# RWKV recurrence: the fifth Y interleaved with the first z, the state per head, the pair blocks by kind, and the last level on 32x32 blocks

## Chip, cores and metric

One core of a Trainium2 chip runs the whole program. Its engines are TensorE (PE, with its weight loads as PEld), VectorE (DVE), ScalarE (ACT), GpSimd (POOL) and SyncE (SP, which issues the DMAs). The metric is the device time of one execution in microseconds; lower is better.

## The reference, cut to what matters

The program is a stack of two blocks on one sequence of 256 tokens of width 1024. Only the RWKV-7 recurrence in the second block's first layer is touched here. It has 16 heads of 64:

```
def wkv7(r, w, k, v, a, b):
    # S_t = S_{t-1} diag(w_t) + (S_{t-1} a_t) b_t^T + v_t k_t^T ;  y_t = S_t r_t
    s0 = zeros(B, H, N, N)                      # H = 16, N = 64
    def step(S, inp):
        r_t, w_t, k_t, v_t, a_t, b_t = inp
        sa = einsum('bhvk,bhk->bhv', S, a_t)
        S = S * w_t[:, :, None, :] + sa[..., None] * b_t[:, :, None, :] \
              + v_t[..., None] * k_t[:, :, None, :]
        return S, einsum('bhvk,bhk->bhv', S, r_t)
    _, ys = lax.scan(step, s0, xs)              # over 256 tokens
```

It is called as `wkv7(r, decay, k_mod, v, -kk, kk * a)`. Before it come six token-shifted mixes and their projections, after it a group norm per head, a gate and an output product; all of those stay as they are.

## The kernel before

The kernel replaces the token-by-token scan by two tiles of 128 tokens. Within a tile and a head the recurrence becomes a triangular system: a strictly triangular 128x128 matrix of products of a and b rows, whose inverse is applied to a right-hand side. The inverse is built for the two diagonal halves of 64 x 64, by doubling: level n joins blocks of 2^n to blocks of 2^(n+1), in two products, z = M X, and then X z and Y z. There are five levels (0 to 4); the last needs only Y, the transposed inverse.

A **unit** (`place`, line 2730 on) is four heads of one token tile: `UNITS` = 8, units 0 to 3 the first tile (t = 0), units 4 to 7 the second. Units alternate between two streams s, each with four PSUM banks: two halves of `acc`, one of `gp`, one of `tp` (`stream_banks`). Two units are always under way: while the newer goes through levels 0 to 2, the older does levels 3 and 4 and then its solution and output. All matmuls here are plain fp32, in two passes each.

The steps of a unit, in order, each with the method that issues it on TensorE and the one that takes its result:

- `pe_columns` (2763): 8 transposes of 128x128 into `gp` and `tp`; `act_columns` copies them to `fm` (two copies of a 512-column bank).
- `pe_pairs` (2779): 8 matmuls of 256 columns fill all four banks; bank m holds head m, and in it two blocks for the system and its output product against u (a = 0) and two against v (a = 1). `dve_masks` (3064) multiplies each bank by the triangular mask `upper` into `mt`, four operations.
- `pe_a_mat` (2797): the transposed system; `dve_first_x` and `dve_first_y` write level 0 into X and Y.
- `pe_z` (2810) for n = 0 to 4: 8 matmuls of 64x64 that use the two off-diagonal quadrants of the array (rows 0 to 63 with columns 64 to 127, and the other way); `act_z` copies half of the columns. `pe_xy` (2823): 8 matmuls for X on the off-diagonal quadrants and 8 for Y on the diagonal ones, issued alternately; for n = 4 the 8 for Y alone. `dve_x` and `dve_y` write them back under a mask.
- `pe_rhs` (2842), taken by `act_rhs`; `pe_u_first`, `pe_carry`, `pe_u_second`, taken by `act_u`, `dve_carry` and `act_u`.
- `pe_y` (2882): for t = 0 first the state, two outer products of 128x128 for each pair of heads, of which `dve_state` keeps the two 64x64 blocks on the diagonal by the mask `pair`; then the output y, for t = 1 with the state's part; `act_y` takes it.

The order on each engine is written out by hand: `pe_core` (2923), `act_core` (3021), `dve_core` (3135). In the body of the loop (lines 2938 to 2957, u the newer and u - 1 the older unit) TensorE's order is

```
pairs(u); z(u-1,3); rhs(u-1); a_mat(u); xy(u-1,3); z(u,0); z(u-1,4); xy(u,0); xy(u-1,4);
z(u,1); u_first(u-1); xy(u,1); carry(u-1); z(u,2); columns(u+1); u_second(u-1); xy(u,2); y(u-1)
```

DVE and ACT do other work in the same loop where it fits: splits of the output weights (`split_hi`, `split_lo`), the bonus weights (`dve_weigh`), and from unit 5 on the group norm of the first tile. POOL has only the group norm's power in it (`pool_gn`). Engines are tied by counting semaphores: each `then_inc` is waited for with `wait_ge`.

Of the kernel before, what the change touches and what calls it, by code (L numbers as in the profile page):

```python
# [22 lines left out]
ALU = mybir.AluOpType  # L23
# [3 lines left out]
P = 128  # L27
# [47 lines left out]
HALF = P // 2  # L75
COLUMN_TILES = (slice(0, HALF), slice(HALF, P))
# [100 lines left out]
def build(nc, a, out):  # L177
    with ExitStack() as ctx:
# [2005 lines left out]
        class TimeMix:  # L2184
# [13 lines left out]
            def __init__(self):  # L2198
# [16 lines left out]
                self.cols, self.pairs, self.masked, self.a_mat = sem(n + "cols"), sem(n + "pairs"), sem(n + "masked"), sem(n + "a_mat")  # L2215
                self.identity, self.first_x, self.first_y = sem(n + "identity"), sem(n + "first_x"), sem(n + "first_y")
# [562 lines left out]
            def pe_pairs(self, T, u):  # L2779

                s, i, t, g = self.place(u)
                fm = self.fm[i % 2][s]
                T.e.wait_ge(self.cols, 2 * (u + 1))
                if i:
                    T.e.wait_ge(self.state_done, min(u - 1, self.GROUPS))
                for j in range(2):
                    if i and j:
                        T.e.wait_ge(self.y_done, u - 1)
                    for a in range(2):
                        for e in range(2):  # L2790
                            part = slice(e * HD, (e + 1) * HD)
                            mm = T.e.matmul(self.stream_banks(s)[2 * j + e][:, 256 * a:256 * a + 256], fm[part, j, 2 + a, :],
                                            fm[part, j, 0:2, :].rearrange("p a s -> p (a s)"), start=True, stop=True)
                            if a:
                                mm.then_inc(*T.one(self.pairs))

            def pe_a_mat(self, T, u):
# [3 lines left out]
                T.e.wait_ge(self.masked, 4 * u + 2)  # L2801
# [8 lines left out]
            def pe_z(self, T, u, n):  # L2810

                s, i, t, g = self.place(u)
                if n == 0:
                    T.e.wait_ge(self.masked, 4 * u + 4)
                    T.e.wait_ge(self.first_x, u + 1)
                else:
                    T.e.wait_ge(self.x_done[s], (LEVELS - 1) * i + n)
                for m in range(4):
                    for at, there in self.crossed():
                        mm = T.e.matmul(gp[there, s, m * HALF:(m + 1) * HALF], self.mt[s][at, m, 0, there], self.x_inv[s][at, m, :], start=True, stop=True)  # L2820
                mm.then_inc(*T.one(self.z[s]))

            def pe_xy(self, T, u, n):
# [7 lines left out]
                for m in range(4):  # L2831
                    at_m = slice(m * HALF, (m + 1) * HALF)
                    if n < LEVELS - 1:
                        for at, there in self.crossed():
                            mm = T.e.matmul(acc[at, s, 512:1024][:, at_m], self.y_inv[s][there, m, :], self.z_buf[s][there, m, :], start=True, stop=True)  # L2835
                        if m == 3:
                            mm.then_inc(*T.one(self.x[s]))
# [43 lines left out]

            def pe_y(self, T, u):
# [3 lines left out]
                if t == 0:  # L2886
                    for j in range(2):
                        dst = acc[:, s, j * P:(j + 1) * P]
                        T.e.matmul(dst, self.pair_rows(5, t, g, j), self.pair_rows(6, t, g, j), start=True, stop=False)
                        mm = T.e.matmul(dst, self.pair_rows(2, t, g, j), self.u_buf[s][:, 2 * j:2 * j + 2, :].rearrange("p m d -> p (m d)"),  # L2890
# [1082 lines left out]
```

## Time and profile before

| what | value |
| --- | --- |
| median of 3 runs | 1389.24 us (1388.77 to 1389.26) |
| profiled execution | 1388.9 us, of which its span is 1387.0 us |
| PE busy | 1362.2 us, 98% of the span |
| DVE, ACT, POOL busy | 847.1, 692.9, 38.0 us |
| granted TensorE clock | 1.000 over the span |
| the loop of `pe_core` (units 1 to 7) | 792.6 to 891.3 us from the span's start |

The span runs from the first to the last instruction. In the timeline a row is a run of like instructions on one engine: start, time to the end of the last, engine, line, what is written and read, rows x columns of the array for a matmul (64\*64), partitions x elements, and how many instructions; an fp32 matmul counts as two. In brackets stands how long the engine sat idle before it and what it waited for. A matmul's time covers its way through the array, so the starts of successive rows, not their lengths, tell how fast TensorE goes on.

### The profile page before, as it was taken

The numbers are of one execution on the slowest core, as the hardware profiler recorded it, in microseconds if no ns is written. First come the engines' busy times: TensorE is split into PE (matmuls) and PEld (weight loads), VectorE is DVE, ScalarE is ACT, GpSimd is POOL, SyncE is SP. The second block draws the span as 40 slices with busy tenths as digits, with TensorE's granted clock in tenths as the row PEclk, the third lists the DMA queues.
The fourth block names the chain that finished last, engine by engine and source line by source line (L and its number), as shares of the span: only waits on it lengthen the run. The fifth ranks groups of instructions, "written<-read, shape, count | busy, mean of one in ns | idle before, by whom it ended". The sixth has DMA issues, their size and how long they took to land.

```text
span 1387.0 us, 23781 instructions
## 1 busy us (share of the span) xinstructions
PE 1362.2 (98%) x8927; PEld 1118.1 (81%) x8927; DVE 847.1 (61%) x1227; ACT 692.9 (50%) x1112; POOL 38.0 (3%) x42
## 2 busy tenths in 40 slices
PE   9999999999999999999999999899999999999999
PEld 7888877778888878888787688778888887788887
DVE  5455568875755464445784777665555677565554
ACT  5444456675465464444553444235444566544443
POOL 0000000000000000000001000110000010000000
PEclk9999999999999999999999999999999999999999
DMA  8655546555444565555352101315555751265553
GB/s 286 224 181 181 182 145 201 165 193 199 160 162 156 149 205 195 194 195 191 115 197 76 62 4 34 112 47 168 184 193 182 226 174 54 84 212 187 183 190 106
DMA packets 145680, 220.25 MB, mean 159 GB/s; under 512 B 16776, under 2 KB 65310, under 8 KB 145472
## 3 DMA queue, kind: packets, MB, share of 16 engines
q1 hardware_dynamic: 145600, 219.14, 48.2%
q8 instruction: 56, 0.92, 0.3%
q14 instruction: 24, 0.20, 0.0%
HBM read 218.04 MB, written 1.05 MB: 158 GB/s over the span
## 4 chain that ended last, share of the span: by engine, by line
PE 90%; DVE 5%; ACT 3%; issue 1%; POOL 1%; DMA 0%; SPq 0%; DVEq 0%; ACTq 0%; POOLq 0%
PE acc L291 12%; PE gp L291 12%; PE acc L293 12%; PE acc L292 12%; PE gp L293 12%; PE gp L292 12%; PE gp L2820 2%; PE tp L969 1%; PE acc L2835 1%; DVE sb_w_lo L280 1%; PE acc L1314 1%; PE tp L291 1%; PE tp L293 1%; PE tp L292 1%; PE gp L1903 1%
## 5 line engine op out<-in xcount | busy, mean ns | idle before, releaser
L280 DVE TENSOR_TENSOR sb_w_lo<-sb_raw,sb_w_hi 128x1024 fp32r<-128x1024 f32 (+1 forms) x380 | 451.6, 1215 | 205.4 <-ACT sb_w_hi L264 203.6
L264 ACT ACTIVATE sb_w_hi<-sb_raw 128x1024 fp32r<-128x1024 f32 (+1 forms) x380 | 387.9, 1053 | 208.1 <-PE acc L293 106.1
L291 PE MATMUL gp<-sb_w_hi,sb_xa_hi 128*128 128x512 f32 (+1 forms) x752 | 298.4, 397 | 2.5 <-DVE sb_w_lo L280 1.1
L293 PE MATMUL gp<-sb_w_lo,sb_xa_hi 128*128 128x512 f32 (+1 forms) x752 | 291.7, 388 | 0.0
L292 PE MATMUL gp<-sb_w_hi,sb_xa_lo 128*128 128x512 f32 (+1 forms) x752 | 291.2, 387 | 0.0
L291 PEld LDWEIGHTS gp<-sb_w_hi,sb_xa_hi 128*128 128x128 f32 x752 | 141.3, 188 | 34.8 <-DVE sb_w_lo L280 3.7
L293 PEld LDWEIGHTS gp<-sb_w_lo,sb_xa_hi 128*128 128x128 f32 x752 | 141.2, 188 | 29.6
L292 PEld LDWEIGHTS gp<-sb_w_hi,sb_xa_lo 128*128 128x128 f32 x752 | 141.5, 188 | 27.2 <-issue 0.5
L291 PE MATMUL acc<-sb_w_hi,sb_mid_hi 128*128 128x512 f32 x400 | 156.2, 390 | 0.0
L293 PE MATMUL acc<-sb_w_lo,sb_mid_hi 128*128 128x512 f32 x400 | 155.8, 389 | 0.0
L292 PE MATMUL acc<-sb_w_hi,sb_mid_lo 128*128 128x512 f32 x400 | 155.6, 389 | 0.0
L820 DVE SCALAR_TENSOR_TENSOR sb_arena<-gp,sb_stat,sb_arena 128x256 f32<-128x256 f32 x44 | 19.6, 481 | 134.9 <-ACT sb_arena L797 134.9
L291 PE MATMUL acc<-sb_w_hi,sb_xa_hi 128*128 128x512 f32 (+1 forms) x240 | 94.8, 395 | 1.6 <-DVE sb_xa_lo L492 1.6
L797 ACT ACTIVATE sb_arena<-gp,sb_stat 128x256 f32<-128x256 f32 x44 | 18.9, 470 | 148.4 <-PE gp L293 148.4
L293 PE MATMUL acc<-sb_w_lo,sb_xa_hi 128*128 128x512 f32 (+1 forms) x240 | 91.9, 383 | 0.0
L292 PE MATMUL acc<-sb_w_hi,sb_xa_lo 128*128 128x512 f32 (+1 forms) x240 | 91.7, 382 | 0.0
L293 PEld LDWEIGHTS acc<-sb_w_lo,sb_mid_hi 128*128 128x128 f32 x400 | 75.1, 188 | 15.6
L292 PEld LDWEIGHTS acc<-sb_w_hi,sb_mid_lo 128*128 128x128 f32 x400 | 75.1, 188 | 15.4
L291 PEld LDWEIGHTS acc<-sb_w_hi,sb_mid_hi 128*128 128x128 f32 x400 | 75.1, 188 | 15.4
L291 PEld LDWEIGHTS acc<-sb_w_hi,sb_xa_hi 128*128 128x128 f32 x240 | 45.1, 188 | 12.1 <-issue 3.4
L293 PEld LDWEIGHTS acc<-sb_w_lo,sb_xa_hi 128*128 128x128 f32 x240 | 45.1, 188 | 9.1
L291 PE MATMUL acc<-sb_w_hi,sb_xb_hi 128*128 128x512 f32 x128 | 51.7, 404 | 0.6 <-DVE sb_xb_lo L3758 0.5
(420 smaller groups left out, 1746.2 us busy)
## 6 DMA issues: line engine op xcount, KB each, us to landing
sb_raw<-in_ffn_w SPq DMA_DIRECT2D x264, 256.0 KB, 4.3
sb_raw<-in_mlp_w SPq DMA_DIRECT2D x256, 256.0 KB, 2.9
sb_raw<-in_w_in SPq DMA_DIRECT2D x72, 256.0 KB, 3.2
sb_raw<-in_a_w_rkv SPq DMA_DIRECT2D x48, 256.0 KB, 4.0
sb_raw<-in_xattn_w_kv SPq DMA_DIRECT2D x32, 256.0 KB, 3.7
sb_raw<-in_w_out SPq DMA_DIRECT2D x16, 256.0 KB, 3.1
sb_raw<-in_xattn_w_q SPq DMA_DIRECT2D x16, 256.0 KB, 3.1
sb_raw<-in_xattn_w_o SPq DMA_DIRECT2D x16, 256.0 KB, 2.9
```

The lines of the kernel that those rows point to most:

```text
L264: A.e.activation(w_hi[:, s, :, 0:n], raw[:, r, :, 0:n], ACT.Copy).then_inc(hi_done, 1)
L280: V.e.tensor_tensor(w_lo[:, s, :, 0:n], raw[:, r, :, 0:n], w_hi[:, s, :, 0:n].bitcast(F32), ALU.subtract).then_inc(lo_done, 1)
L291: e.matmul(dst, xh, wh, start=start, stop=False)
L292: e.matmul(dst, xl, wh, start=False, stop=False)
L293: return e.matmul(dst, xh, wl, start=False, stop=stop)
L797: A.e.activation(self.silu[:, t, 0:256], gp[:, t, 0:256], ACT.Silu, scale=self.norm.st[:, t:t + 1]).then_inc(self.acted, 1)
L820: V.e.scalar_tensor_tensor(self.mid_rows[:, t, 0:256], gp[:, t, 256:512], self.norm.st[:, t:t + 1], self.silu[:, t, 0:256], ALU.mult, ALU. ...
L969: mm = T.e.transpose(tp[:, b, (2 * j + t) * P:(2 * j + t + 1) * P], self.mid_rows[:, t, at:at + P], ident)
L1314: mm = T.e.matmul(self.side(n)[:, j * self.KEYS[t]:(j + 1) * self.KEYS[t]], q, kk, start=True, stop=True)
L1903: mm = T.e.matmul(gp[:, head % 2, j * SEQ:(j + 1) * SEQ], rows(3)[:, c, head * XHD + j * P:head * XHD + (j + 1) * P], self.p_cols[:, c, he ...
L2820: mm = T.e.matmul(gp[there, s, m * HALF:(m + 1) * HALF], self.mt[s][at, m, 0, there], self.x_inv[s][at, m, :], start=True, stop=True)
L2835: mm = T.e.matmul(acc[at, s, 512:1024][:, at_m], self.y_inv[s][there, m, :], self.z_buf[s][there, m, :], start=True, stop=True)
```

## The change

Five things change, all inside the recurrence.

1. **Pair blocks by kind.** `pe_pairs` is called twice a unit, with a = 0 (the blocks against u) and a = 1 (those against v); each call fills two banks. DVE masks only the first two banks. ACT copies the other two unmasked (`act_rest`), and POOL multiplies the copies in place by the mask (`pool_rest`); `pe_rhs` waits for that.
2. **Fifth Y beside the first z.** `pe_xy(u-1, 4)` is gone from the loop. A new step `pe_z_beside(u)` issues, head by head, the two matmuls of z(u,0) and then the two of the older unit's last Y.
3. **Last level on 32x32 blocks.** z(·,4) and the last Y are done on the 32x32 blocks that the masks keep (`pe_z_last_head`, `pe_last_head`).
4. **State per head.** Eight matmuls of 64 columns, two heads on the two halves of the array's columns, replace the four 128x128 outer products; `s_buf` is cleared by POOL beforehand, and DVE writes the diagonal blocks alone.
5. **Order.** `pe_y` is split: `pe_y_first` holds the part of y that needs no u. The three hand-written orders are rearranged.

The diff, cut to its core:

```diff
+QUARTER = P // 4
...
+                self.pairs_rest, self.rest, self.rest_masked = Later(mix.relu_in, 8), Later(mix.relu, 8), Later(mix.masked, 2)
+                self.state_clear = Later(mix.scored, 16)
...
             def pool(self, G):
                 self.pool_rows(G)
-                for n in range(3):
+                G.e.wait_ge(self.rows_ready, NT)
+                G.e.memset(self.s_buf, 0.0).then_inc(*G.one(self.state_clear))
+                for u in range(self.UNITS):
+                    self.pool_rest(G, u)
+                    if u == self.UNITS - 2:
+                        self.pool_gn(G, 0)
+                for n in range(1, 3):
                     self.pool_gn(G, n)
...
-            def pe_pairs(self, T, u):
+            def pe_pairs(self, T, u, a):
...
                 for j in range(2):
...
+                    for e in range(2):
+                        part = slice(e * HD, (e + 1) * HD)
+                        mm = T.e.matmul(self.stream_banks(s)[2 * a + e][:, 256 * j:256 * j + 256], fm[part, j, 2 + a, :],
+                                        fm[part, j, 0:2, :].rearrange("p a s -> p (a s)"), start=True, stop=True)
+                        if j:
+                            mm.then_inc(*T.one(self.pairs_rest if a else self.pairs))
...
+            def pe_z_head(self, T, u, m):
+                s = u % 2
+                for at, there in self.crossed():
+                    mm = T.e.matmul(gp[there, s, m * HALF:(m + 1) * HALF], self.mt[s][at, m, 0, there], self.x_inv[s][at, m, :], start=True, stop=True)
+                return mm
+            def quarter(self, at, lower):
+                return slice(at.start + lower * QUARTER, at.start + (lower + 1) * QUARTER)
+            def pe_z_last_head(self, T, u, m):
+                s = u % 2
+                for at, there in self.crossed():
+                    top, bottom = self.quarter(at, 0), self.quarter(there, 1)
+                    mm = T.e.matmul(gp[bottom, s, m * HALF:m * HALF + QUARTER], self.mt[s][top, m, 0, bottom], self.x_inv[s][top, m, 0:QUARTER],
+                                    start=True, stop=True)
+                return mm
...
+            def pe_last_head(self, T, u, m):
+                s = u % 2
+                for at, there in self.crossed():
+                    top, bottom = self.quarter(there, 0), self.quarter(there, 1)
+                    mm = T.e.matmul(acc[top, s, m * HALF + QUARTER:(m + 1) * HALF], self.z_buf[s][bottom, m, 0:QUARTER],
+                                    self.y_inv[s][bottom, m, QUARTER:HALF], start=True, stop=True)
+                return mm
+            def pe_z_beside(self, T, u):
+                s, i, t, g = self.place(u - 1)
+                self.pe_z_waits(T, u, 0)
+                T.e.wait_ge(self.inv_y_done[s], LEVELS * i + LEVELS - 1)
+                T.e.wait_ge(self.z_done[s], LEVELS * i + LEVELS)
+                for m in range(4):
+                    first = self.pe_z_head(T, u, m)
+                    last = self.pe_last_head(T, u - 1, m)
+                    if m == 3:
+                        first.then_inc(*T.one(self.z[u % 2]))
+                        last.then_inc(*T.one(self.inv_y[s]))
...
             def pe_rhs(self, T, u):
+                T.e.wait_ge(*stage(self.rest_masked, 2 * u + 2))
...
             def pe_y(self, T, u):
+                if t == 0:
+                    for j in range(2):
+                        heads = [(2 * j + e, acc[at, s, (2 * j + e) * HD:(2 * j + e + 1) * HD]) for e, at in enumerate(COLUMN_TILES)]
+                        for m, dst in heads:
+                            T.e.matmul(dst, self.head_rows(5, t, g, m), self.head_rows(6, t, g, m), start=True, stop=False)
+                        for m, dst in heads:
+                            mm = T.e.matmul(dst, self.head_rows(2, t, g, m), self.u_buf[s][:, m, :], start=False, stop=True)
...
             def pe_core(self, T):
                 for u in range(1, self.UNITS):
-                    (the order quoted above)
+                    self.pe_z(T, u - 1, 3)
+                    self.pe_pairs(T, u, 0)
+                    self.pe_xy(T, u - 1, 3)
+                    self.pe_pairs(T, u, 1)
+                    self.pe_z(T, u - 1, 4)
+                    self.pe_a_mat(T, u)
+                    self.pe_rhs(T, u - 1)
+                    self.pe_z_beside(T, u)
+                    if u + 1 < self.UNITS:
+                        self.pe_columns(T, u + 1)
+                    self.pe_xy(T, u, 0)
+                    self.pe_u_first(T, u - 1)
+                    self.pe_z(T, u, 1)
+                    self.pe_carry(T, u - 1)
+                    self.pe_xy(T, u, 1)
+                    self.pe_u_second(T, u - 1)
+                    self.pe_z(T, u, 2)
+                    self.pe_y_first(T, u - 1)
                     self.pe_xy(T, u, 2)
                     self.pe_y(T, u - 1)
...
             def act_core(self, A):      (loop body, in its new order)
+                    z(u-1,3); rest(u,0); z(u-1,4); rhs(u-1); z(u,0); rest(u,1); columns(u+1); u(u-1,0); z(u,1); u(u-1,1); z(u,2); ...
+            def act_rest(self, A, u, e):
+                A.e.wait_ge(*stage(self.pairs_rest, 2 * u + e + 1))
+                A.e.activation(self.pair_blocks(s, 1, e), self.pair_bank(s, 1, e), ACT.Copy).then_inc(*A.one(self.rest))
+            def pool_rest(self, G, u):
+                G.e.wait_ge(self.first_y, 2 * (u + 1))
+                for e in range(2):
+                    G.e.wait_ge(*stage(self.rest, 2 * u + e + 1))
+                    r = self.pair_blocks(s, 1, e)
+                    G.e.tensor_tensor(r, r, const("upper").rearrange("p (j x) -> p j x", j=2), ALU.mult).then_inc(*G.one(self.rest_masked))
...
             def dve_core(self, V):      (loop body, in its new order)
+                    masks(u) x2; x(u-1,3); y(u-1,3); first_x(u); first_y(u); y(u-1,4); x(u,0); y(u,0); carry(u-1); x(u,1); y(u,1); ...
```

## Rows read from the trace of the kernel before

**Rows 1.** The page: TensorE's line of part 1, the granted clock of part 2.

```profile
PE 1362.2 (98%) x8927; PEld 1118.1 (81%) x8927; DVE 847.1 (61%) x1227; ACT 692.9 (50%) x1112; POOL 38.0 (3%) x42
...
PEclk9999999999999999999999999999999999999999
```

**Rows 2.** Busy time by stretch: units 3 to 7 of the loop; columns in the head.

```profile
core 0: us, PE busy (x) PEld busy (x) DVE busy (x) ACT busy (x) POOL busy (x), PEclk, DMA share, GB/s
...
820.57:834.51 13.94, 13.56 (x348) 11.89 (x344) 10.86 (x23) 6.63 (x15) 0.00 (x0) 1.00 0.01 3
834.51:848.74 14.23, 13.85 (x348) 12.07 (x344) 10.81 (x23) 5.68 (x14) 0.00 (x0) 1.00 0.01 3
848.74:862.46 13.72, 13.34 (x356) 11.79 (x352) 10.63 (x22) 4.74 (x13) 0.00 (x0) 1.00 0.25 80
862.46:876.19 13.73, 13.34 (x356) 11.79 (x352) 10.76 (x22) 5.68 (x14) 2.20 (x1) 1.00 0.01 4
876.19:891.30 15.11, 12.92 (x348) 11.27 (x344) 10.13 (x21) 2.91 (x9) 1.60 (x1) 1.00 0.75 254
```

**Rows 3.** Timeline of TensorE, unit 3: start, time, engine, line, instruction, shapes, count.

```profile
820.58 1.13 PE L2792 MATMUL acc<-sb_shade 64*128 64x256 f32 x8
...
822.50 0.68 PE L2820 MATMUL gp<-sb_arena 64*64 64x64 f32 x16
823.12 0.69 PE L2853 MATMUL tp<-sb_arena 128*64 128x64 f32 x16
823.73 0.46 PE L2806 MATMUL acc<-sb_shade 64*64 64x64 f32 x16
824.01 0.22 PE L2839 MATMUL acc<-sb_arena,sb_gain_b 64*64 64x64 f32 x1
...
824.91 0.68 PE L2820 MATMUL gp<-sb_shadow,sb_shade 64*64 64x64 f32 x16 [0.25 <-DVE sb_shadow L3079]
825.40 0.66 PE L2820 MATMUL gp<-sb_arena 64*64 64x64 f32 x16
...
826.07 0.27 PE L2835 MATMUL acc<-sb_shadow 64*64 64x64 f32 x2
...
826.14 0.25 PE L2835 MATMUL acc<-sb_shadow 64*64 64x64 f32 x2
...
826.20 0.25 PE L2835 MATMUL acc<-sb_shadow 64*64 64x64 f32 x2
...
826.59 0.63 PE L2839 MATMUL acc<-sb_arena,sb_gain_b 64*64 64x64 f32 x16
827.28 0.68 PE L2820 MATMUL gp<-sb_shadow,sb_shade 64*64 64x64 f32 x16
...
831.42 0.27 PE L2835 MATMUL acc<-sb_shadow 64*64 64x64 f32 x1
...
832.34 0.49 PE L2889 MATMUL acc<-sb_arena 128*128 128x128 f32 x2
...
833.43 0.34 PE L2901 MATMUL tp<-sb_arena 128*64 128x64 f32 x4
```

**Rows 4.** Timeline of DVE, unit 3: masks, first X, first level's X.

```profile
821.74 1.29 DVE L3069 TENSOR_TENSOR sb_shade<-acc,sb_consts 128x512 f32<-128x512 f32 x2 [0.27 <-PE acc L2792]
...
824.33 0.44 DVE L3079 COPY_PREDICATED sb_shadow<-sb_levels,acc 128x128 f32<-128x128 uint8 x1
...
826.78 0.44 DVE L3094 COPY_PREDICATED sb_shadow<-sb_levels,acc 128x128 f32<-128x128 uint8 x1 [0.51 <-PE acc L2835]
...
833.54 0.61 DVE L3119 SCALAR_TENSOR_TENSOR sb_gain_b<-acc,sb_stat,sb_consts 128x128 f32<-128x128 f32 x2 [0.62 <-PE acc L2890]
```

**Rows 5.** Timeline of ACT, unit 3: a copy of one 512-column bank.

```profile
830.80 0.60 ACT L2986 ACTIVATE sb_arena<-gp 128x512 f32<-128x512 f32 x1 [0.30 <-PE gp L2775]
```

**Rows 6.** Groups by form, POOL, whole span: busy us, mean ns, idle before.

```profile
L3320 POOL TENSOR_TENSOR sb_stat<-sb_stat,sb_half 128x16 f32<-128x16 f32 x1 | 3.8, 3803 | 120.8 <-DVE sb_stat L3271 120.8
...
L1188 POOL MEMSET sb_arena<- 128x128 f32 x1 | 0.2, 204 | 0.3 <-POOLq L3964 0.3
```

More of the change, by code:

```diff
@@ L2777, in pe_columns @@
                     mm.then_inc(*T.one(self.turned))
[L2779 removed]
+            def pe_pairs(self, T, u, a):
                 s, i, t, g = self.place(u)
                 fm = self.fm[i % 2][s]
[L2783 to L2795 removed]
+                if a == 0:
+                    T.e.wait_ge(self.cols, 2 * (u + 1))
+                    if i:
+                        T.e.wait_ge(self.state_done, min(u - 1, self.GROUPS))
+                elif i:
+                    T.e.wait_ge(self.y_done, u - 1)
+                for j in range(2):
+                    for e in range(2):
[4 more added lines that the diff above has]
+                            mm.then_inc(*T.one(self.pairs_rest if a else self.pairs))
             def pe_a_mat(self, T, u):
@@ L2831, in pe_xy @@
                 for m in range(4):
+                    if n == LEVELS - 1:
+                        mm = self.pe_last_head(T, u, m)
+                        continue
                     at_m = slice(m * HALF, (m + 1) * HALF)
[L2833 to L2837, printed above, removed]
+                    for at, there in self.crossed():
+                        mm = T.e.matmul(acc[at, s, 512:1024][:, at_m], self.y_inv[s][there, m, :], self.z_buf[s][there, m, :], start=True, stop=True)
+                    if m == 3:
+                        mm.then_inc(*T.one(self.x[s]))
                     for at, there in self.crossed():
@@ L2880, in pe_u_second, with pe_y_first @@
                 mm.then_inc(*T.one(self.u))
+            def pe_y_first(self, T, u):
+                s, i, t, g = self.place(u)
+                if u + 2 < self.UNITS:
+                    T.e.wait_ge(self.cols, 2 * (u + 3))
+                for j in range(2):
+                    if t:
+                        for at, there in self.crossed():
+                            T.e.matmul(tp[at, s, j * P:(j + 1) * P], self.fm[i % 2][s][:, j, 1, at], self.s_buf[:, 2 * g + j, :], start=j == 0, stop=True,
+                                       skip_group_check=True)
+                    for m in (2 * j, 2 * j + 1):
+                        for at, there in self.crossed():
+                            T.e.matmul(tp[at, s, m * HD:(m + 1) * HD], self.mt[s][:, m, 3, at], self.head_rows(6, t, g, m),
+                                       start=t == 0 and m == 0, stop=False, skip_group_check=True)
             def pe_y(self, T, u):
@@ L2977, in pe_core @@
                 self.pe_out_part(T, 0, 0, range(3, 4))
+                self.pe_y_first(T, last)
                 self.pe_y(T, last)
```

97 lines of the change are left out of this document (44 added, 53 removed).

## The prediction

> **What bounds the kernel now.** I read the page first: TensorE (PE) is busy 98% of the span at the full granted clock, so a microsecond added to or taken from its queue is nearly a microsecond of the run [rows 1]. The diff touches only the recurrence (`pe_core`, `act_core`, `dve_core`). The second view is the table by stretch, one stretch a unit of that loop, from one `pe_pairs` to the next [rows 2]. Units 3 and 4 (of the four with an older unit of the first token tile) take 13.9 and 14.2 us, units 5 and 6 take 13.7, unit 7 takes 15.1. DVE is busy 10.8 of 13.94 us and ACT 6.6, so neither fills a unit. The third view is TensorE's timeline of unit 3 [rows 3]; I split its 13.94 us into work, shape changes and waits.
>
> **Work.** Every fp32 matmul is two passes. A pass of 64 columns starts 0.058 us after the one ahead of it on its part of the array (826.14 to 826.20 for X) [rows 3]. One step of a z, X/Y or u product is eight such passes deep, 0.466 us. Summed: the pairs are 8 passes of 0.213 = 1.71; twelve 8-deep steps 5.59; rhs 0.47; a_mat, spread over four quadrants, 0.23; the transposes 0.87; u_second, partly beside X and Y, 0.29; the state 0.88; y 0.94. Together 10.98.
>
> **Shape changes.** z at 822.50 is followed 0.62 us later by rhs, and rhs 0.61 us later by a_mat [rows 3]. Each is 0.466 of passes, and the rest, 0.145, is paid where the rows x columns of the matmul change (64\*64 to 128\*64 and back). a_mat to X/Y, both 64\*64, pays nothing of the kind (0.28 for four passes). A unit has eight changes: pairs, z, rhs, a_mat, transposes, u_second, state, y. With 0.06 more at the three 128-column ones that is 1.34.
>
> **Waits.** TensorE stands before z0 (0.43: 824.01 + 0.47 to 824.91), X0 (0.20), z1 (0.22) and the state (0.31: 831.42 + 0.47 + 0.145 to 832.34), and about 0.4 in small ones: 1.55 [rows 3]. The three parts make 13.87 of the 13.94 seen.
>
> **The change, part by part**, for a first-tile unit.
>
> *State per head.* Four matmuls of 128 columns (1.09 us from 832.34 to 833.43, with its change [rows 3]) become eight of 64, two column halves beside each other: eight passes, 0.47. Work falls by 0.41, and the y after it has the same 128\*64 shape, so that change goes. DVE's two state operations (0.6 us) become two smaller ones: off the path.
>
> *Last level on 32x32 blocks.* z4 and Y4 each halve their columns, 0.466 to 0.233 if a pass follows its column count: −0.47 together. No row shows a 32-column pass; the bounds are 0.23 and 0.47 a step, so 0 to −0.47, and I take the lower because the 64- and 128-column passes of rows 3 scale with columns (0.058, 0.11).
>
> *Pair blocks by kind.* DVE masks two banks a unit and not four, 1.2 us less [rows 4]. ACT copies the other two, 2 x 0.6 as for the same bank size in `act_columns` [rows 5]; ACT then has 7.8 us of work in a 14 us unit. POOL multiplies these copies by the mask, two operations of 512 columns. They start after `first_y` and are due at `rhs` of the next iteration, some 11 us later, so they cost nothing below about 5 us each. POOL's rows are far off on both sides: a memset of 128 columns in 0.20 us gives 0.8 us for 512 (estimate), and a 16-column power takes 3.8 us [rows 6]. The memset is the nearer as plain streaming; I take about 1 us. The memset of `s_buf` sits ahead of all this. The group norm's power stays behind unit 6's two operations, which end before its variance is ready: free.
> The Trainium skill (GPSIMD Engine Reference, "Elementwise — side-by-side cycle accounting") has 4497 ns for a two-input fp32 operation of 2048 columns, by which one here would be an estimated 1.1 us; no run here shows it, and the sum would not move.
>
> *New waits.* `rhs` now waits for POOL's masks, and behind it on TensorE stand z_beside, the transposes and all that follows; z_beside waits for ACT's first copy too, since z0 lands in the bank that it empties (done some 0.9 us before `first_x`, so hidden). On ACT that copy stands ahead of z4's, which comes out about as it ends. On DVE the state waits for POOL's memset, long past. No DMA moves, and SP's waits (y taken, bonus) keep their places in the units.
>
> *Order.* The old unit's y is split (`pe_y_first` ahead of X/Y 2), u_second leaves its place beside X/Y (+0.18), transposes move up to cover ACT's z0 copy. The old waits mostly go. What stays, by the rows' latencies: z_beside waits for `first_x`, which ends 1.04 after a_mat starts (823.73 to 824.77 [rows 3, 4]) with 0.14 to PE, while a_mat, rhs and two changes fill 0.99: 0.19. z1 waits for x0, done 1.15 after X0 starts (827.22 [rows 4]): 0.22. X1 waits 0.20 for ACT's z1, z2 0.13 for x1, z4 0.05 for x3 (now behind two masks). Sum 0.79 against 1.55.
>
> *Changes of shape, which I find decisive.* The new order is z3, pairs, X/Y3, pairs, z4 (32), a_mat, rhs, z_beside, transposes, X/Y0 to z2, y_first, X/Y2, state and y. That is 13 changes. Inside `pe_z_beside`, heads alternate: two 64x64 products, two 32x32, four times over, seven more. Twenty against eight: +1.74 at 0.145. No row shows 32x32 beside 64x64, so the seven inner ones cost between 0 and 0.145 each. I take 0.145, because every change of rows or of columns in rows 3 pays it. The reason for doubt is that in all those the next matmul also needs a part of the array that the last one still used, whereas here the 32x32 blocks lie in the other two quadrants.
> The Trainium skill says (TensorEngine Tiling (Array Packing), "Key Properties") "Changing tiling mode (not just tile) drains the TensorE", which speaks for the full price; a sentence behind it, that tiles operate independently, is the rival's. The rows agree with the first for every change they have.
>
> *Sum.* Work 10.98 − 0.41 − 0.47 + 0.18 = 10.28; changes 20 x 0.145 + 0.18 = 3.08; waits 0.79: 14.15, against 13.87 by the same reckoning: **+0.28 a unit**, 1.1 for units 1 to 4. Units 5 and 6 have no state product to save, and pay the same changes. That alone is +0.6 in unit 5 (14.3 against 13.72 [rows 2]). In unit 6 the group norm's four 1.2 us operations on DVE, now nearer the unit's end because TensorE reaches X1 later, hold x2 and the masks: +0.9. Unit 7's masks wait for POOL's power (3.8 us [rows 6]), and those masks now gate z4 as well as a_mat, so the chain from there pays the inner changes with no cover: +1.5. Unit 0 and the last unit's tail stay: both are filled by the v and output products and by DVE's chain. Total +4.1. The profiled execution took 1388.9 us (span 1387.0 and 1.9 around it), 0.34 under the median of 1389.24: **1393.4 us** on the median.
>
> **Rivals.**
> *Inner changes are free.* Last Y on the diagonal quadrants then runs beside z0, as X and Y do (16 matmuls in 0.47 + 0.05, 826.07 to 826.59 [rows 3]). A unit loses seven changes (1.02) and 0.23 of passes: 14.15 − 1.25 = 12.9, −0.9 each for units 1 to 4, −0.5 for 5 and 6 (DVE's extra work holds x2 there), about 0 for unit 7. −4.5 at best, some −3.5 with waits that come out behind a shorter queue: 1385.5, faster. It ends faster than before by 0.2%, and breaks even where an inner change costs about 0.06 (4.1 / 49 under 0.145). For it: X and Y do share the quadrants. Against it: every change seen pays.
> *A 32-column pass costs as much as a 64-column one.* +0.47 a unit on my sum, +3.3: 1396.7. Where the weight load, not the columns, sets the pace, this decides.
> *POOL turns out slow.* From 5 us per operation, `rhs` waits; at 6 us each it is about +1 us a unit at the worst: 1399. The memset row speaks against it.
> *DVE's relief gives nothing.* That is already in my sum: TensorE, not DVE, sets the unit.
>
> **How the numbers follow.** Inner changes paid: 0.70 (with the 32-column rival 0.12 of it); free: 0.27; POOL slow: 0.03. The likeliest case alone runs from 1390.5 to 1397.5: inner changes at 0.10 to 0.19, and the pass bounds. The range to hold 8 in 10 must take in most of the free case: 1385.0 to 1397.5. About 0.2% (2.8 us) is what a measurement can tell from no change. Of the paid case three quarters lie above 1392.0, so slower 0.53 + 0.03 = 0.56; the rest of it and 0.08 of the free case are within 0.2%: 0.25; faster 0.19.
>
> **What the profile after would show.** Right: in unit 3 the stretch between the first z0 matmul and the first transpose is about 1.8 us, z0 and Y4 rows alternate in time without overlap, and TensorE's units take 14.1 to 14.5 us. Wrong: that stretch is about 0.6 us, and a unit takes about 13. POOL's rows below 2 us each, and no TensorE wait ended by POOL, confirm that part. Two masks a unit, over 2.5 us after the pairs start (1.16 and 1.29 [rows 3, 4]), confirm DVE's. The forecast fails if 32x32 needs no change of shape, or if the small waits that I summed to 0.79 vanish (−0.5 a unit) or double.

## The result and the profile after

| | before | after |
| --- | --- | --- |
| median of 6 runs | 1389.25 us | 1399.28 us (1398.55 to 1405.62) |
| ratio | | 1.0081, 95% interval 1.0070 to 1.0091 |
| profiled execution, span | 1387.0 us | 1401.3 us |
| mean granted clock | 1.000 | 0.991 in the profile, 0.989 to 0.995 in the six runs |

The change is 10.0 us slower. The forecast was 1393.4: the right sign, 5.9 us short, and outside its range (1385.0 to 1397.5).

The page of after, TensorE's and the clock's lines (compare [rows 1]): busy 98% as before, but two slices of the clock's line are below full.

```profile
PE 1375.5 (98%) x8959; PEld 1124.8 (80%) x8959; DVE 836.1 (60%) x1211; ACT 700.1 (50%) x1128; POOL 59.3 (4%) x59
...
PEclk9999999999999999999999999889999999999999
```

Busy time by stretch, from one unit's pairs to the next (units 3 to 7, then the tail; columns as in [rows 2]).

```profile
core 0: us, PE busy (x) PEld busy (x) DVE busy (x) ACT busy (x) POOL busy (x), PEclk, DMA share, GB/s
822.59:836.64 14.05, 13.80 (x353) 11.57 (x353) 9.40 (x21) 7.10 (x18) 2.55 (x2) 1.00 0.01 4
836.64:850.76 14.12, 13.87 (x356) 11.56 (x352) 9.32 (x21) 6.31 (x16) 2.55 (x2) 1.00 0.01 3
850.76:866.80 16.04, 14.42 (x356) 12.00 (x352) 9.38 (x20) 5.78 (x16) 2.54 (x2) 1.00 0.21 68
866.80:881.81 15.01, 14.22 (x357) 11.91 (x353) 9.57 (x20) 6.33 (x16) 4.51 (x3) 1.00 0.01 3
881.81:899.97 18.16, 16.20 (x333) 13.99 (x329) 8.92 (x18) 3.62 (x10) 4.39 (x3) 0.72 0.64 212
899.97:926.00 26.03, 23.98 (x212) 15.98 (x208) 10.81 (x17) 3.79 (x9) 2.91 (x1) 0.74 0.00 1
```

Units 3 and 4 are where the forecast had them. The loss lies later (us): unit 5 16.0 against 13.7, unit 6 15.0 against 13.7, unit 7 18.2 against 15.1 [rows 2], the tail 26.0 against 20.2; the last two at a mean clock of 0.72 and 0.74.

`pe_z_beside` in TensorE's timeline, unit 3:

```profile
826.86 0.33 PE L2832 MATMUL gp<-sb_shadow,sb_shade 64*64 64x64 f32 x4
827.12 0.25 PE L2860 MATMUL acc<-sb_arena,sb_gain_b 32*32 32x32 f32 x4
827.30 0.33 PE L2832 MATMUL gp<-sb_shadow,sb_shade 64*64 64x64 f32 x4
...
828.63 0.66 PE L2784 MATMUL gp<-sb_consts,sb_arena 128*128 128x128 f32 x4
```

It runs from 826.86 to 828.63, 1.77 us (forecast: about 1.8), z0 and the last Y one after the other. One head's pair of products takes 0.44 (826.86 to 827.30).

Below, a stand is a time in which TensorE runs no matmul. TensorE's longest waits from 793 to 930 us (engine, line, releaser; total, times, longest), after's four and the longest one of before:

```profile
PE acc L292 <- DVE sb_xa_lo L493: 2.1, 1, 2.1
PE gp L2844 <- DVE sb_arena L3190: 1.7, 1, 1.7
PE acc L2860 <- issue: 1.4, 1, 1.4
PE gp L2844 <- DVE sb_shadow L3190: 0.6, 1, 0.6
```

```profile
PE acc L291 <- DVE sb_xa_lo L492: 1.6, 1, 1.6
```

In the order of the run, after's are: in unit 5 1.4 us inside `pe_z_beside`, where the profile shows nothing that it waited for; in unit 6 0.6 us before z4, for x3; in unit 7 1.7 us at the same place; in the tail 2.1 us before the first output product (before's 1.6 us is the same place). The windows of the last two stands, and of what follows each:

```profile
884.63:886.36 1.73, 0.00 (x0) 0.00 (x0) 1.73 (x5) 0.60 (x1) 0.00 (x0) 1.00 1.10 265
887.67:897.90 10.23, 10.00 (x174) 9.00 (x170) 4.37 (x11) 2.45 (x7) 2.54 (x2) 0.50 0.65 237
908.46:910.51 2.05, 0.00 (x0) 0.03 (x1) 0.86 (x3) 1.94 (x4) 0.00 (x0) 1.00 0.00 0
911.55:925.10 13.55, 13.55 (x59) 9.43 (x59) 3.65 (x6) 0.76 (x2) 2.91 (x1) 0.50 0.00 0
```

Within 1.3 us of TensorE's return the granted clock is 0.50, which is 1.2 in place of 2.4 GHz, for 10.2 and 13.6 us. Unit 7's stand comes from DVE's queue:

```profile
883.69 1.23 DVE L3381 TENSOR_TENSOR sb_arena<-sb_arena,sb_stat 128x1024 f32<-128x1024 f32 x1 [2.39 <-POOL sb_stat L3417]
884.83 1.28 DVE L3147 TENSOR_TENSOR sb_shade<-acc,sb_consts 128x512 f32<-128x512 f32 x2
886.03 0.28 DVE L3190 COPY_PREDICATED sb_arena<-sb_levels,acc 128x128 f32<-128x128 uint8 x1
```

The group norm's scaling waits for POOL's power, unit 7's masks stand behind it, and x3 behind them. In before the same scaling held up the same masks and x3, but z4 stood behind a_mat, X/Y 3 and z0 in TensorE's queue, so that x3 was ready when z4's turn came. What showed was 0.45 us before a_mat and 0.70 before z0 (0.25 in unit 3 [rows 3]); now z4 is ahead of a_mat. Unit 7 of before, one row of DVE and two of TensorE:

```profile
877.83 1.23 DVE L3284 TENSOR_TENSOR sb_arena<-sb_arena,sb_stat 128x1024 f32<-128x1024 f32 x1 [2.38 <-POOL sb_stat L3320]
```

```profile
880.30 0.46 PE L2806 MATMUL acc<-sb_shade 64*64 64x64 f32 x16 [0.45 <-DVE sb_shade L3069]
881.93 0.68 PE L2820 MATMUL gp<-sb_shadow,sb_shade 64*64 64x64 f32 x16 [0.70 <-DVE sb_shadow L3079]
```

### The profile page after: what moved, and what is told of

Read it like the earlier page. It is cut to its first block, busy times and chain, and to the rows that moved or that the text cites. A ratio compares the mean times of both kernels' runs of the same rounds, so it can differ in the third digit from the quotient of the medians.

```text
span 1401.3 us, 23874 instructions
## 1 busy us (share of the span) xinstructions
PE 1375.5 (98%) x8959; PEld 1124.8 (80%) x8959; DVE 836.1 (60%) x1211; ACT 700.1 (50%) x1128; POOL 59.3 (4%) x59
## 3 DMA queue, kind: packets, MB, share of 16 engines
HBM read 218.04 MB, written 1.05 MB: 156 GB/s over the span
## 4 chain that ended last, share of the span: by engine, by line
PE 90%; DVE 5%; ACT 3%; issue 1%; POOL 1%; POOLq 0%; ACTq 0%; DVEq 0%
PE acc L292 12%; PE acc L294 12%; PE acc L293 12%; PE gp L292 12%; PE gp L294 12%; PE gp L293 12%; PE gp L2832 2%; PE tp L970 1%; PE acc L2891 1%; DVE sb_w_lo L281 1%; ACT sb_arena L408 1%; ACT sb_xa_hi L461 1%; PE acc L1315 1%; ACT sb_w_hi L265 1%; PE tp L292 1%
## 5 line engine op out<-in xcount | busy, mean ns | idle before, releaser
L292 PEld LDWEIGHTS acc<-sb_w_hi,sb_xa_hi 128*128 128x128 f32 x240 | 45.9, 191 | 12.9 <-issue 3.9
L421 POOL TENSOR_TENSOR sb_stat<-sb_stat,sb_half 128x1 f32<-128x1 f32 x26 | 16.0, 617 | 928.5 <-DVE sb_stat L412 928.5
```

The costliest lines, as they stand in the source:

```text
L292: e.matmul(dst, xh, wh, start=start, stop=False)
L421: G.e.tensor_tensor(self.st[:, t:t + 1], self.st[:, t:t + 1], half[:, 0:1], ALU.pow).then_inc(*G.one(self.ready))
```

## The experiments

Ratios are to before, run beside each kernel on the same chip, with their 95% intervals in brackets; before's median there was 1389.44 to 1389.70, and 1389.25 beside after, so times of different kernels compare to some 0.5 us. A diff shows the lines that matter, and `...` marks a cut. A period is from the last y matmul of one unit to that of the next: before 13.94, 13.93, 14.24 (units 2 to 4), 13.72, 13.72, 15.11 (5 to 7), 20.20 (tail); after 14.32, 14.32, 14.13, 15.95, 15.09, 18.78, 26.18.

### Two suspects, apart and together

**late_scale**: the scaling goes from the end of unit 6 to the middle of unit 7, and the addition behind it.

```diff
                     elif u == half_way + 2:
-                        self.dve_gn_add(V, 0)
+                        self.dve_gn_scale(V, 0)
                         self.dve_bonus(V, 1)
...
                     elif u == half_way + 2:
+                        self.dve_gn_add(V, 0)
                         self.dve_shift(V, 1)
...
-                    elif u == half_way + 1:
-                        self.dve_gn_scale(V, 0)
```

> The group norm's scaling of the first token tile, which waits for POOL's power, goes from the end of unit 6 in DVE's queue to the middle of unit 7, behind unit 7's masks and x3. Theory A (the 1.73 us for which TensorE stands before z4 in unit 7, 884.63 to 886.36, makes the granted clock fall to 0.5 until 897.9): the stall goes, the clock stays at 1.00 through units 7, and both the stall (1.7) and the half clock (some 4 to 5 us of the 10.2 us at 0.5) come back: 1392.5. Theory B (the clock falls because the new order is thin in passes everywhere, stall or no stall): only the stall comes back, 1397.6, and the granted clock still shows 0.5 in unit 7.

1391.85 us, ratio 1.0023 [1.0009, 1.0037]. The stand of 1.7 us is gone, the clock is 1.00 through unit 7 and the tail, and 7.4 us come back, as theory A said (it had 6.8):

```profile
879.49:894.19 14.70, 13.46 (x352) 11.21 (x348) 7.98 (x19) 3.89 (x11) 5.14 (x3) 1.00 0.78 261
894.19:914.38 20.19, 18.13 (x216) 12.02 (x212) 12.12 (x19) 3.78 (x9) 2.91 (x1) 1.00 0.01 2
```

The tail's stand is still there in this profile (2.06 us, 902.83 to 904.89), with the full clock behind it. Three of its ten runs still had a mean clock of 0.995 or 0.996 and took 1395.8 to 1397.7; so unit 7's stand is not the only source.

**grouped**: z0 whole, then the last Y whole.

```diff
                 for m in range(4):
                     first = self.pe_z_head(T, u, m)
+                first.then_inc(*T.one(self.z[u % 2]))
+                for m in range(4):
                     last = self.pe_last_head(T, u - 1, m)
-                    if m == 3:
-                        first.then_inc(*T.one(self.z[u % 2]))
-                        last.then_inc(*T.one(self.inv_y[s]))
+                last.then_inc(*T.one(self.inv_y[s]))
```

> z_beside issues all eight matmuls of z0 and then all eight 32x32 ones of the last Y, so one change of shape inside it in place of seven; nothing else changes. If each inner change costs 0.145 us, the stretch from the first z0 matmul to the first transpose falls from 1.77 to about 0.90 us, and seven units give back 6.1 us: 1393.2, with the half clock of unit 7 unchanged. If ACT's copy of z0 and its first x wait hide the changes, the units keep 14.1 to 14.3 us and the time stays over 1398.

1388.89 us, ratio 0.9997 [0.9987, 1.0007]: 10.4 us better than after, 4 more than forecast. Units 2 to 5 take 13.55, 13.53, 13.34 and 13.53. In TensorE's timeline the stretch is 0.99 (838.72 to 839.71):

```profile
838.72 0.68 PE L2832 MATMUL gp<-sb_arena 64*64 64x64 f32 x16
839.34 0.44 PE L2860 MATMUL acc<-sb_shadow 32*32 32x32 f32 x16
839.71 0.55 PE L2784 MATMUL gp<-sb_consts,sb_arena 128*128 128x128 f32 x3
```

Six changes fewer, 0.78 less: 0.13 each. The stand before z4 is the same 1.73 us, and the clock falls behind it too, but for 3.4 us only:

```profile
878.39:880.12 1.73, 0.00 (x1) 0.01 (x1) 1.73 (x5) 0.60 (x1) 0.00 (x0) 1.00 1.00 297
880.60:884.01 3.41, 3.41 (x56) 3.07 (x56) 1.32 (x3) 0.66 (x2) 1.26 (x1) 0.50 1.04 387
884.01:890.76 6.75, 6.42 (x210) 5.82 (x208) 4.52 (x10) 2.07 (x6) 1.28 (x1) 1.00 0.54 199
```

**wide_last**: the last level on 64x64 blocks, still beside z0.

```diff
-                    mm = self.pe_z_last_head(T, u, m) if n == LEVELS - 1 else self.pe_z_head(T, u, m)
+                    mm = self.pe_z_head(T, u, m)
...
-                    mm = T.e.matmul(acc[top, s, m * HALF + QUARTER:(m + 1) * HALF], self.z_buf[s][bottom, m, 0:QUARTER],
-                                    self.y_inv[s][bottom, m, QUARTER:HALF], start=True, stop=True)
+                    mm = T.e.matmul(acc[there, s, m * HALF:(m + 1) * HALF], self.z_buf[s][there, m, :],
+                                    self.y_inv[s][there, m, :], start=True, stop=True)
```

> The last level's z and Y are done on 64x64 blocks again, still head by head beside z0; so z_beside has no change of shape inside, and z4 to a_mat none either. If shapes are what costs: z_beside 1.77 to 0.52 (z0 and Y share the array on different quadrants), z4 dearer by 0.23, one more change saved (0.145): -1.15 us a unit, -8 in all, 1391.3 with unit 7's half clock unchanged. If the halved passes of the 32x32 blocks were the gain and the changes hidden: slower than 1399.3 by up to 0.47 a unit, 1402.

1386.92 us, ratio 0.9981 [0.9972, 0.9991], units of 13.27, 1.05 less than after (forecast 1.15). Seven units make 7.4 of the 12.4 us that it gains on after; the other 5.0 fit the clock, though no run separates them: the 1.73 us stand before z4 of unit 6 is there as in after, and in this profile the clock is full behind it. Now z0 and Y overlap, and the stretch is 0.63 (837.79 to 838.42):

```profile
837.79 0.27 PE L2832 MATMUL gp<-sb_arena 64*64 64x64 f32 x2
837.81 0.27 PE L2859 MATMUL acc<-sb_shadow 64*64 64x64 f32 x2
...
838.26 0.23 PE L2859 MATMUL acc<-sb_shadow 64*64 64x64 f32 x2
838.42 0.66 PE L2784 MATMUL gp<-sb_consts,sb_arena 128*128 128x128 f32 x4
```

**wide_late**: both edits, wide_last and late_scale.

> Both edits: 64x64 for the last level and the scaling behind unit 7's masks. If the two costs are separate they add: 1399.3 - 8 - 6.8 = 1384.5, below the kernel before. If what z_beside gives back turns into waits for DVE and ACT (their chain from a_mat to the first X takes 1.04 us), units stay above 13.7 us and the time is 1388 to 1390.

1385.09 us, ratio 0.9967 [0.9954, 0.9979], every run at a clock of 1.000: faster than before by 4.3 us (1389.44 beside it), and 0.6 over the 1384.5 that the two costs add up to. The full clock doesn't mean that no stand is left: its profile has one of 1.50 us in unit 7 (884.92 to 886.43), with nothing that TensorE waited for.

### Whether a stand alone is enough, and what is on the path

**add_early**: before, with unit 7's masks held up.

```diff
                     elif u == half_way + 2:
-                        self.dve_gn_add(V, 0)
                         self.dve_bonus(V, 1)
...
                         self.dve_gn_scale(V, 0)
+                        self.dve_gn_add(V, 0)
```

> The kernel before, with the group norm's addition of the first token tile (1.22 us on DVE) taken from the middle of unit 7 to the end of unit 6, so ahead of unit 7's masks; no work is added. TensorE's wait for the masks before a_mat of unit 7 (0.5 us) becomes about 1.7 us, the length that the changed kernel has before z4. Theory A, the stall by itself brings the clock down: most runs show a granted clock of 0.995 or less and the median is 1396. Theory B, the stall brings it down only with the thin stretch behind it (20 changes of shape a unit): the clock stays at 1.000 in most runs and the median is 1389.4 + 1.2 = 1390.6, or less where the addition, out of the middle of unit 7, frees x2.

1389.99 us, ratio 1.0000 [0.9991, 1.0009]: near theory B's time (1390.6), yet not as it was put, since eight of the ten runs show a clock of 0.999 or less. A stand of 1.73 us makes the clock fall in the old order too, but for 3.4 us:

```profile
879.67:881.40 1.73, 0.03 (x2) 0.00 (x0) 1.73 (x4) 0.38 (x1) 0.00 (x0) 1.00 0.99 268
882.85:886.26 3.41, 3.23 (x78) 3.25 (x80) 1.69 (x6) 0.56 (x2) 0.00 (x0) 0.50 1.02 353
886.26:892.00 5.74, 5.74 (x167) 5.30 (x164) 3.90 (x10) 1.31 (x4) 0.00 (x0) 1.00 0.48 178
```

So the fall comes behind the stand in either order. Whether what TensorE does next decides how long it lasts is the next question.

**grouped_7** and **alternate_7** test that: `pe_z_beside` grouped in unit 7 alone, or alternating in unit 7 alone.

```diff
+                grouped = u == self.UNITS - 1
...
+                    if not grouped:
+                        last = self.pe_last_head(T, u - 1, m)
...
+                if grouped:
+                    for m in range(4):
+                        last = self.pe_last_head(T, u - 1, m)
```

In alternate_7 the first line is `grouped = u < self.UNITS - 1`.

> The changed kernel, with z_beside grouped (all of z0, then all of the last Y) in unit 7 alone; units 1 to 6 keep their seven inner changes, and the 1.7 us stall before z4 in unit 7 stays. Theory A, the stall brings the clock to 0.5 and the thin alternating z_beside right behind it keeps it there (10.2 us in the changed kernel, 3.4 us where every z_beside was grouped): the low stretch falls to about 3.4 us, and the time to 1399.3 - 0.8 - about 4 = 1394 to 1395. Theory B, what the units before the stall look like decides: the low stretch stays near 10 us, 1398.5.

> The reverse: z_beside grouped in units 1 to 6, alternating in unit 7 alone. Theory A: the low stretch is about 10 us again, 1388.9 + 0.8 + about 4 = 1393 to 1394. Theory B: about 3.4 us, 1389.7.

1394.61 us, ratio 1.0035 [1.0023, 1.0048], and 1393.88, ratio 1.0023 [1.0007, 1.0039]: theory A's times, both. But in the two profiles unit 7's low stretch is as long in the one as in the other, which neither theory had (3.4 and some 10 us). The first two rows are grouped_7's, the last two alternate_7's:

```profile
882.93:884.66 1.73, 0.01 (x1) 0.00 (x0) 1.73 (x5) 0.60 (x1) 0.00 (x0) 1.00 1.16 259
886.42:893.25 6.83, 6.83 (x147) 6.59 (x142) 2.70 (x9) 1.81 (x5) 2.54 (x2) 0.50 0.90 337
```

```profile
879.53:881.26 1.73, 0.00 (x0) 0.00 (x0) 1.73 (x5) 0.60 (x1) 0.00 (x0) 1.00 1.05 258
883.14:889.97 6.83, 6.60 (x125) 5.83 (x128) 1.89 (x6) 1.80 (x5) 2.53 (x2) 0.50 0.87 319
```

Unit 7's own alternation is thus worth several microseconds in the median (alternate_7 is 5.0 above grouped, or 3.6 by the ratios, and grouped_7 4.7 below after; one unit's changes are 0.8 of each). How it does that is not shown: a single profile doesn't fix the length, and alternate_7's ten runs spread from 1387.7 (clock 1.000) to 1396.5 (0.991). grouped_7's profile has a second low stretch, 3.4 us behind the tail's stand (from 906.90).

**pool_twice**: each of POOL's two masks written twice, everything else as in after.

```diff
-                    G.e.tensor_tensor(r, r, ..., ALU.mult).then_inc(*G.one(self.rest_masked))
+                    G.e.tensor_tensor(r, r, ..., ALU.mult).then_inc(*G.one())
+                    G.e.wait_ge(*G.last)
+                    G.e.tensor_tensor(r, r, ..., ALU.mult).then_inc(*G.one(self.rest_masked))
```

> The changed kernel with POOL's mask applied twice (the second time changes nothing), so 4 x 1.27 us a unit on POOL in place of 2 x 1.27; TensorE's program is the same to the instruction. If POOL has the slack that was reckoned (the masks of a unit end at 830.68, the rhs that wants them starts at 840.24), the time is the changed kernel's, 1398.5 to 1405, every run with the clock below 1.000. If rhs is close to waiting for POOL: +1 to +2.5 us a unit, 1407 to 1416. It is also a second look at the 1.43 us for which TensorE stood in unit 5's z_beside with nothing to wait for: if that comes with the program's layout it is there again, if with chance it is gone.

1399.59 us, ratio 1.0065 [1.0039, 1.0090], of four runs. POOL's slack is real: the masks take 1.27 us and no wait of TensorE is ended by POOL. Unit 5's stand of 1.4 us is gone with the same instructions on TensorE, and the unit takes 14.32: that stand comes by chance. Unit 7 takes 18.79 and the tail 24.63, with 10.2 us at 0.50 in each; one run at 0.999 took 1393.11.

**state_only**: before, with the state per head alone (point 4 of the change as the diff has it; memset, `pe_y`'s eight matmuls and `dve_state`).

```diff
-                        T.e.matmul(dst, self.pair_rows(5, t, g, j), self.pair_rows(6, t, g, j), start=True, stop=False)
...
+                        for m, dst in heads:
+                            T.e.matmul(dst, self.head_rows(5, t, g, m), self.head_rows(6, t, g, m), start=True, stop=False)
```

> The kernel before with the state per head alone: eight matmuls of 64 columns in place of four of 128, s_buf cleared by POOL, DVE writing the diagonal blocks. By the prediction's terms four units each lose 0.41 of passes and one change of shape of 0.145: -2.2 us, 1387.2. If the state's end only moves a wait (x2 of the newer unit, or the pairs' copy): within 0.5 us of 1389.4.

1387.45 us, ratio 0.9983 [0.9974, 0.9992]. Units 2 to 4 fall to 13.35, 13.35, 13.32: 0.6 in the first two, 0.9 in unit 4.

**best**: wide_late, with unit 5's `dve_shift(V, 0)` moved to the end of unit 6.

```diff
-                    elif u == half_way:
+                    elif u == half_way + 1:
                         self.dve_shift(V, 0)
```

> The 64x64 last level and the late scaling together (1385.1), and the bonus shift of the first token tile (1.22 us on DVE) taken from the end of unit 5 to the end of unit 6. TensorE's wait of 0.6 us for x3 before z4 of unit 6 goes, unit 6 falls from 14.04 towards 13.26: 1384.4. If unit 7's masks then come late instead (its wait there is 0 now), what unit 6 gains unit 7 loses: 1385.1.

1385.56 us, ratio 0.9972 [0.9962, 0.9981]. Unit 6 falls from 14.04 to 13.35 in the profile, as forecast. Unit 7 rises from 14.76 to 15.22, so some of it is lost there, as the second branch had it; the median doesn't follow, and half of its runs lie at 1386.1 or above.

**grouped_late** and **twos_late** have late_scale's edit; the first has grouped's too, the second alternates two heads of z0 with two of the last Y.

```diff
...
+                for h in range(2):
+                    for m in (2 * h, 2 * h + 1):
+                        first = self.pe_z_head(T, u, m)
+                    for m in (2 * h, 2 * h + 1):
+                        last = self.pe_last_head(T, u - 1, m)
```

> Grouped in all units, and the group norm's scaling behind unit 7's masks, so neither inner changes nor the stall. Beside the kernel with the late scaling alone (1391.85): six changes less a unit, seven units; units of 13.55 against 14.33 us were seen, so -5.5: 1386.4. Beside the one with 64x64 products and the late scaling (1385.1) it prices the 32x32 blocks without seven changes: z_beside 0.99 against 0.63 us and one change at z4, +0.2 to +0.3 a unit, again 1386.5 to 1387.

> Late scaling, and z_beside alternating by twos: two heads of z0, two of the last Y, twice: three inner changes. At one price a change (0.13) the units stand at 14.33 - 4 x 0.13 = 13.81 us and the time is 1391.85 - 3.6 = 1388.2. If the price were in the first change alone, or in the number of heads, units would be at 14.3 or at 13.6.

grouped_late 1386.44 us, ratio 0.9980 [0.9968, 0.9992], as forecast. twos_late 1391.19, ratio 1.0011 [0.9995, 1.0027], 3 us over the forecast: four of its ten runs have a clock of 0.993 to 0.995. Units 2 and 3 are as forecast (13.79), and the stretch is 1.25, from 825.60 to 826.85:

```profile
825.60 0.45 PE L2832 MATMUL gp<-sb_shadow,sb_shade 64*64 64x64 f32 x8
825.98 0.31 PE L2860 MATMUL acc<-sb_arena,sb_gain_b 32*32 32x32 f32 x8
...
826.85 0.66 PE L2784 MATMUL gp<-sb_consts,sb_arena 128*128 128x128 f32 x4
```

With seven, three and one inner changes the stretch is 1.77, 1.25, 0.99: a straight line, 0.13 us each.

The profile of twos_late is one of the four (1396.15 us, 0.995), and unit 7's 1.73 us stand is gone from it. Its low clock lies behind the tail's stand, and the tail takes 26.20 us as in after. So that stand is a source by itself, and a likely one for late_scale's three runs too:

```profile
901.61:903.66 2.05, 0.00 (x0) 0.03 (x1) 0.86 (x3) 1.95 (x4) 0.00 (x0) 1.00 0.00 0
905.12:918.77 13.65, 13.65 (x69) 10.05 (x70) 3.26 (x5) 0.76 (x2) 2.91 (x1) 0.50 0.00 0
```

### The stand in the tail

**after_tail**, **late_tail** and **best_tail**: after, late_scale and best, each with ACT's copies for the output product ahead of the group norm's square.

```diff
-                self.act_gn(A, 1)
                 for g in range(2):
                     self.turn.act_wide(A, 0, g, self.spare_bank(g), XA)
+                self.act_gn(A, 1)
```

> The changed kernel with one reorder on ACT behind the loop: the two copies that feed the output product go ahead of the group norm's square. TensorE's second long stand (2.1 us before the first output product, 908.46 to 910.51, after which the clock was at 0.5 from 911.5 to 925) should shrink to about 0.9 us; the 1.7 us stall of unit 7 stays. If that second stand is what brings the second low stretch: none behind the loop, the low stretch of unit 7 stays, and the time is 1399.3 - 1.2 - 2 to 4 (it is not in every run) = 1394 to 1396. If the low clock behind the loop only carries on from unit 7's: -1.2, 1398.

> The late scaling and the same reorder on ACT: neither stand is left, while every z_beside still alternates seven times. If the two stands are all that brings the clock down, all runs show a clock of 0.998 or more (with the late scaling alone 3 of 10 were at 0.995 or 0.996) and the median is 1391.4 - 1.2 = 1390.2: what is left of +0.9 us over the kernel before is the changes of shape. If the thin order itself brings it down, some runs are still at 0.995, near 1396.

> The version with the 64x64 last level, late scaling and shift, plus the reorder on ACT: TensorE's wait before the first output product falls from 1.6 to about 0.4 us: 1385.3 - 1.2 = 1384.1. If DVE's order, not ACT's copy, ends that wait: 1385.3.

after_tail 1394.00 us, ratio 1.0028 [1.0016, 1.0039]: 5.3 below after, of which the stand itself (2.1 to 0.8 us) is 1.3. late_tail 1391.08, ratio 1.0015 [1.0005, 1.0026]; half of its runs lie at 1389.9 to 1390.6, the forecast, and the others above it with clocks down to 0.996. So its first branch, all runs at 0.998 or more, failed by one run (1395.6): two stands are not all. best_tail 1385.37, ratio 0.9961 [0.9947, 0.9976], five runs, no gain over best in the median. Its profile shows what may hide the gain: the tail falls from 20.21 to 18.91, but unit 5 has a stand of 1.60 us (851.44 to 853.04) with nothing that it waited for, and takes 15.12 against 13.26.

after_tail's profile shows a third source. Unit 5's stand is back (855.73, first row), and this time the clock falls behind it: the unit takes 18.34 us. Its unit 7 (third row) has the 1.7 us stand at a full clock.

```profile
855.73:857.15 1.42, 0.00 (x0) 0.00 (x0) 0.03 (x1) 0.00 (x0) 1.26 (x1) 1.00 0.04 6
857.35:864.18 6.83, 6.83 (x95) 5.95 (x95) 1.02 (x3) 2.53 (x6) 1.27 (x1) 0.50 0.01 2
...
883.33:899.28 15.95, 13.53 (x352) 11.20 (x348) 9.12 (x20) 4.00 (x11) 5.15 (x3) 1.00 0.69 240
899.28:918.19 18.91, 18.14 (x216) 12.02 (x212) 10.78 (x18) 4.01 (x9) 2.91 (x1) 1.00 0.01 2
```

## Why the prediction was wrong, step by step

**Changes of shape: right.** The seven inner changes are paid, at 0.13 each (taken: 0.145). The Trainium skill's rule (TensorEngine Tiling (Array Packing), "Key Properties") that a change of mode drains TensorE agrees with the 1.77, 1.25 and 0.99 us. The rival that they are free is refuted; what it described (z0 and Y on different quadrants at once) needs one shape for both, as in wide_last.

**Passes: right.** A 32-column pass follows its columns: in grouped the last Y starts 0.37 before the transposes (839.34 and 839.71), which is 0.23 and a change. The state per head was put at −0.55 a unit and measured −0.6, and −0.9 in unit 4. POOL's operation was put at 1 us and takes 1.27, off the path.

**Units at the full clock: right in sum, in part by luck.** Where the clock is full, from after's periods, and for those with a low clock or unit 5's stand from pool_twice (unit 5), after_tail (unit 7) and late_scale (tail), the differences to before are: up to the end of loop unit 1 0.74 (its last y matmul starts at 807.23 against 806.49; 0.25 of it lies ahead of the recurrence, whose first transposes start at 777.01 against 776.76), units 2 to 4 0.38, 0.39 and −0.11, together 1.4 (forecast 1.1); unit 5 0.60 (0.6); unit 6 1.37 (0.9: the 0.6 us for x3 behind DVE's bonus and shift was undercounted); unit 7 0.84 (1.5); tail 0 (0). Their sum is 4.2 us against the forecast's 4.1, but unit 6 was put 0.5 too low and unit 7 0.7 too high, which nearly cancel.

**The granted clock: the step that failed.** The sum priced each stand of TensorE by its length, put the clock's share at nothing, and said of the last unit's tail that it stays. The page of before had shown a full clock, and I took it as given. Not even before always keeps it: of its 102 runs beside the experiments 11 show a clock of 0.996 to 0.998 and took 1390.4 to 1394.4 us. In after all six are at 0.995 or below. In the profiled run what is left of its 14.65 us up to the last y matmul is 1.63 for unit 5's stand (15.95 − 14.32), 2.83 for unit 7's low clock (18.78 − 15.95) and 5.99 for the tail's (26.18 − 20.19): 10.45, and with 4.2 the whole. In the median, which has no trace, 4.2 of the 10.0 us leave some 5.8 for these three. The saved last-level products even added to it: in the tail they made a stand of 1.6 us into one of 2.1 in front of the same product (it is 1.57 again in wide_last, with 64x64 blocks). The Trainium skill (TensorE: Matmul & The Clock Gate, "Part 1: The HAM clock gate") says that the clock's level follows how busy TensorE has been; the 0.50 behind the stands agrees.

**Two readings beside it.** The free rival's unit of 12.9 is 0.97 under 13.87, not 0.9. The 0.31 us before the state was for the most part work: X/Y 2, mixed with u_second there, starts its last pass at 832.05. Neither moves the sum.

**What stays open.** A stand makes the low clock possible, not certain: the same 1.73 us gave 10.2 us of it in after, 3.4 in grouped and add_early, none in wide_last and after_tail; the same 1.43 in unit 5 none in after and 6.8 in after_tail. The gains of removing them don't add either: unit 7's alone 7.4, the tail's alone 5.3, both 8.2. That the new order brings the clock down without any stand isn't ruled out for the runs that have no profile, late_tail's one at 0.996 among them. And unit 5's stand, with nothing in the profile that it waits for, was not tried by a run. It is in five of the fourteen profiles of the new order (0.9 us in alternate_7, 1.4 to 1.6 in after, after_tail, twos_late and best_tail). In these five the queue that carries instructions (q8 in the profile, packets of 16 KB) has a gap of 7.2 to 7.7 us between the starts of two packets, ending in unit 5; in the other nine no gap that ends there is over 6.1 us. That points to instructions that came late, and shows no more than that the two go together.

## What to carry to other kernels

Count changes of the matmul's shape as an item of their own: 0.13 us each here, so two interleaved products should have one shape or not alternate. When a reorder makes TensorE stand longer (here for 1.4 to 2.1 us), price the half clock that may come behind it as well as the stand, and repeat the run often enough to see how often it comes. An operation on a side engine that waits for a slow one (DVE's scaling for POOL's power) belongs behind the work that TensorE waits for.

## What the hardware showed that I had not expected

The granted clock fell to 0.50 after single stands of 1.4 to 2.1 us in a kernel that is otherwise 98% busy, and stayed there for 3.4 to 13.6 us. In the seventeen profiles it did so eleven times ahead of the last 2 us of the span, each time 0.2 to 1.9 us after such a stand had ended. A stand of 1.39 us in the attention behind this layer (1160.58 to 1161.97 in before), which all seventeen have, never brought it. At 0.50 a head's pair in `pe_z_beside` took 0.66 us (after, unit 7, rows below) against 0.44: half the clock cost 1.5 times the time there, not twice. If the passes alone doubled, from 0.17 (2 x 0.058 + 2 x 0.029) to 0.35, the two changes went from 0.27 to 0.31 (an estimate from these rows).

```profile
888.59 0.48 PE L2832 MATMUL gp<-sb_shadow,sb_shade 64*64 64x64 f32 x4
...
889.25 0.48 PE L2832 MATMUL gp<-sb_shadow,sb_shade 64*64 64x64 f32 x4
```
